# A four-layer trunk on eight cores: the last feed-forward stage in three parts, its down weights held on chip, and another order of the first loads

## The chip, the cores and the metric

The kernel runs on the eight cores of one Trainium2 chip. Each core does one sequence of the batch by itself: 2048 tokens of 1024 channels; no core waits for another, but all read from the same chip's memory. The metric is the device time of the slowest core in microseconds (us), as the median of several executions.

## The reference

Four layers; even ones mix tokens by a causal convolution, odd ones by trailing means. Each mixer is followed by a SwiGLU feed-forward, and both by a layer norm over the 1024 channels of `alpha * x + sublayer(x)`.

```
D_FF = 2816; CONV_WIDTH = 31; POOL_WINDOWS = (2, 4, 8, 16)

def conformer_conv(x, w_in, b_in, w_dw, b_dw, ln_g, ln_b, w_out, b_out):
    h = jnp.einsum('bsd,de->bse', x, w_in) + b_in          # (B, S, 2D)
    val, gate = jnp.split(h, 2, axis=-1)
    h = val * jax.nn.sigmoid(gate)
    h = lax.conv_general_dilated(h, w_dw, ...) + b_dw      # causal, depthwise, width 31
    h = jax.nn.silu(layer_norm(h, ln_g, ln_b))
    return jnp.einsum('bsd,de->bse', h, w_out) + b_out

def swiglu(x, w_gate, w_up, w_down):
    h = jax.nn.silu(x @ w_gate) * (x @ w_up)
    return h @ w_down

def reference(x, ...):
    for i in range(DEPTH):
        mix = conformer_conv(x, ...) if i % 2 == 0 else multiscale_pool(x, ...)
        x = layer_norm(alpha * x + mix, ln1_g[i], ln1_b[i])
        x = layer_norm(alpha * x + swiglu(x, ...), ln2_g[i], ln2_b[i])
    return x
```

## The kernel before, in words

Channels lie on the 128 partitions (eight groups, index `c`), tokens in the free dimension, in four blocks of 512 (index `q`). Two neighbouring blocks make a pair (`pr`; `h` is the block within it). `R` holds the residual stream in float32 for all tokens, `xT` the bf16 copy that the matmuls read (one half for each pair), `hT` the hidden values of one half of the feed-forward (11 groups of 128 of the 2816), `Y` the convolution's or the means' values of one block.

**Order of the work.** For each layer and pair there is a mixer stage and a feed-forward stage. Every operation is entered in a list by `S.op` with the keys it reads and writes, an estimated duration and sometimes a boost. `S.plan` runs a small model of the five queues (TensorE, ScalarE, VectorE, GpSimd, SyncE), takes in each the ready operation of the longest remaining chain plus boost, and so fixes one order for each engine. On the chip each engine works down its list and waits on semaphores, also where the model had an operation come earlier. DMAs are issued by GpSimd (weights, which are cast from float32 to bf16 on the way) and by SyncE (x, constants, the convolution's scratch, the output).

**Weights** go through two rings: `wF` with four slots for the feed-forward, `wM` with three for the mixers. A `load` is entered when a slot's work is done and is for four (three) slots further on.

**Feed-forward** (`ffn_stage`), in two halves `hf` of the hidden size. For each of 11 groups `jj` one 512 KB load brings gate and up weights; for each of the two blocks 8 matmuls go into one PSUM bank (gate) and 8 into another (up); ScalarE takes the silu, VectorE multiplies (line 527). Then for each `c` one 352 KB load brings down weights, 11 matmuls for each block follow, and VectorE adds the bank to `R` (line 493). In the very last half (`LAST`, `hf == 1`) the down projection does all eight `c` for block 2 and then all eight for block 3, with the eight down loads made twice.

**Norms.** `ln_acc` adds up values and squares over the eight channel groups (lines 400 to 405; squares on ScalarE, line 396), `ln_finish` has TensorE sum over the partitions with a matrix of 1/1024 in float32, then square root, reciprocal (line 426), and eight subtractions (429) and eight multiplications (431), which stand on VectorE except for block 2 of the last layer, where `norm` is `"pool"`: GpSimd. The last layer's scaling (`to_R`, line 445) is followed by a write of two channel groups to `y`.

**Convolution** (first layer, pair 0). `ins` multiplies by the input weights (`conv_in`), the gated result goes to scratch `ud` in memory and comes back shifted in four copies (`x4`); `conv_taps` builds a 128x1024 matrix from the taps on VectorE (line 584, into `w4`, two buffers) for each block and channel group and multiplies 32 small matmuls. `conv_mid` is the inner norm, `conv_out` the output projection.

**The start.** All 16 loads of x (512 KB each, line 717) are issued on SyncE in block order, the constants among them; `first_cast` makes `xT` (ScalarE, line 726) and scales `R` (VectorE, line 729). Three mixer weight loads are made at once, the second and third after the second and third load of block 0 (`("R", 2, 0)`, `("R", 4, 0)`). The first four feed-forward loads are entered when the scratch of block 0 has been written. All matmuls are recorded at line 813.

Of the kernel before, what the change touches and what calls it, by code (L numbers as in the profile page):

```python
# [8 lines left out]
AF = mybir.ActivationFunctionType  # L9
# [216 lines left out]
def build(layers):  # L226
# [17 lines left out]
    with es:  # L244
# [33 lines left out]

        def rq(c, q):
            return R[:, c, q * NT:(q + 1) * NT]  # L280
# [73 lines left out]
        for pr, L in order:  # L354
            for hf in range(2):
                for jj in range(HJ):
                    fseq.append((("gu", pr, L, hf, jj), wgu_d[L][hf * HJ + jj], 2048))
                for _ in range(2 if (pr, L) == LAST and hf == 1 else 1):
                    for c in range(8):
                        fseq.append((("d", pr, L, hf, c), wd_d[L][hf * 8 + c], HJ * 128))  # L360
# [23 lines left out]
        def sums(st):  # L384
            if st < 2:
                return lnS[:, st, :], lnQ[:, st, :], [("LS", st)], [("LQ", st)]
            return (hT32[:, 8, :], hT32[:, 9, :], [("HT", 8, 0), ("HT", 8, 1)], [("HT", 9, 0), ("HT", 9, 1)])

        def ln_acc(st, c, z, zkeys, z_first=None):
            s_, q_, sk, qk = sums(st)  # L390
            if c == 0:
# [4 lines left out]
            S.op("act", lambda e: e.activation(out=lnX[:, i, :], in_=z, func=AF.Square),  # L396
                 reads=zkeys, writes=[("LX", i)], dur=0.65)
            if c == 1:
                z0, k0 = z_first
                S.op("dve", lambda e: e.tensor_tensor(out=s_, in0=z0, in1=z, op=ALU.add),  # L400
                     reads=list(k0) + list(zkeys), writes=sk, dur=DV)
            else:
                S.op("dve", lambda e: e.tensor_tensor(out=s_, in0=s_, in1=z, op=ALU.add),  # L403
                     reads=sk + list(zkeys), writes=sk, dur=DV)
            S.op("dve", lambda e: e.tensor_tensor(out=q_, in0=q_, in1=lnX[:, i, :], op=ALU.add),  # L405
                 reads=qk + [("LX", i)], writes=qk, dur=DV)

        def ln_finish(st, tiles, banks, out, norm="dve"):

            bm, bq = banks  # L410
            s_, q_, sk, qk = sums(st)

            def mm(e):
                e.matmul(ps[:, bm, :], onesm, s_, start=True, stop=True)
                return e.matmul(ps[:, bq, :], onesm, q_, start=True, stop=True)
            S.op("pe", mm, reads=sk + qk + [("C0",)], writes=[("PS", bm), ("PS", bq)], dur=1.75)
            i = flip("lnX")
            S.op("act", lambda e: e.activation(out=lnX[:, i, :], in_=ps[:, bm, :], func=AF.Square),
                 reads=[("PS", bm)], writes=[("LX", i)], dur=0.65)
            S.op("act", lambda e: e.activation(out=s_, in_=ps[:, bm, :], func=AF.Copy),  # L420
                 reads=[("PS", bm)], writes=sk, dur=0.65)
            S.op("dve", lambda e: e.tensor_tensor(out=q_, in0=ps[:, bq, :], in1=lnX[:, i, :], op=ALU.subtract),
                 reads=[("PS", bq), ("LX", i)], writes=qk, dur=DV)
            S.op("act", lambda e: e.activation(out=q_, in_=q_, func=AF.Sqrt, bias=EPS, scale=1.0),
                 reads=qk, writes=qk, dur=0.7, table="sqrt")
            S.op("dve", lambda e: e.reciprocal(out=q_, in_=q_), reads=qk, writes=qk, dur=3.4)  # L426
            for c in range(8):
                z, zk = tiles[c]
                S.op(norm, lambda e, z=z: e.tensor_tensor(out=z, in0=z, in1=s_, op=ALU.subtract),  # L429
                     reads=list(zk) + sk, writes=zk, dur=DV if norm == "dve" else 1.3)  # L430
                S.op(norm, lambda e, z=z: e.tensor_tensor(out=z, in0=z, in1=q_, op=ALU.mult),  # L431
                     reads=list(zk) + qk, writes=zk, dur=DV if norm == "dve" else 1.3)
                out(c)

        def r_tiles(q):
            return [(rq(c, q), [("R", c, q)]) for c in range(8)]

        def to_xT(c, q, g, b):
# [490 lines left out]
```

How the kernel before makes its waits and increments, by code:

```python
        def run(name, e):  # L818
            for waits, fn, inc in S.ops[name]:
                waits = list(waits)
                fused = None
                if fn is not None and waits:
                    fused = waits.pop()
                for sk, val in waits:
                    e.wait_ge(sems[sk], val)
                if fn is not None:
                    if name == "pe":
                        px = FirstIns(e)
                        ins = fn(px)
                        first = px.first
                    else:
                        ins = fn(e)
                        first = ins
                    if fused is not None:
                        first._wait_ge(sems[fused[0]], fused[1])
                    ins.then_inc(sems[inc[0]], inc[1])
```

## Time and profile before

| | us |
|---|---|
| median of three runs (lowest, highest) | 2504.61 (2503.14, 2520.57) |
| the profiled execution | 2510.31 |
| its span on the slowest core (core 5) | 2507.8 |
| spans of the other cores | 2478.4 to 2504.2 |
| TensorE busy on core 5 | 2397.4 |
| VectorE, ScalarE, GpSimd busy | 1666.7, 1091.8, 223.0 |

The span is the time from the first to the last instruction of a core in that execution; all rows below are of core 5. A busy matmul row is pipelined: its mean duration (380 ns for 512 columns) is longer than the distance from one to the next.

### The profile page before, as it was taken

What the parts mean: (1) busy time and instruction counts of PE and PEld (TensorE: products, weight loads), DVE (VectorE), ACT (ScalarE), POOL (GpSimd) and SP (SyncE); (2) the same over time, 40 slices, a digit from 0 to 9 for tenths busy, and PEclk for the clock granted to TensorE, in tenths of its full rate; (3) what the DMA queues carried; (4) which work ended last, traced back from release to release, by engine and by line L of the source; (5) the groups of instructions that cost most, each with busy time, mean ns of one, the idle gap of its engine ahead of it and who ended that gap; (6) DMA issues with size and microseconds to landing.
All of it is one profiled execution on the core that took longest, in us unless ns stands there. A gap on an engine that the chain in (4) does not pass through costs nothing.

```text
span 2507.8 us, 32014 instructions; the slowest of 8 cores (2478.4 to 2507.8 us)
## 1 busy us (share of the span) xinstructions
PE 2397.4 (96%) x12320; PEld 1067.7 (43%) x12320; DVE 1666.7 (66%) x2357; ACT 1091.8 (44%) x1606; POOL 223.0 (9%) x404
## 2 busy tenths in 40 slices
PE   4897899999999999999999999999999999999994
PEld 1342344444444444444444444444444444444441
DVE  3369678548875886644775826875887588665237
ACT  4345545415362535264364554453536253524013
POOL 0000000010100010000100000001010000000013
PEclk9998899999999999999999999999999999999997
DMA  8896566544444354458664477755354534446554
GB/s 207 146 166 112 92 103 100 92 75 71 80 77 79 66 93 69 80 98 150 106 103 72 82 125 126 127 90 79 67 83 66 82 63 77 68 79 133 83 85 107
DMA packets 110374, 241.68 MB, mean 96 GB/s; under 512 B 11792, under 2 KB 52752, under 8 KB 110224
## 3 DMA queue, kind: packets, MB, share of 16 engines
q0 software_dynamic: 55296, 179.07, 43.9%
q1 hardware_dynamic: 54928, 60.58, 11.9%
q8 instruction: 98, 1.61, 0.3%
q14 instruction: 52, 0.43, 0.1%
HBM read 401.87 MB, written 16.78 MB: 167 GB/s over the span
## 4 chain that ended last, share of the span: by engine, by line
PE 88%; issue 3%; DMA 3%; DVE 3%; SPq 1%; ACT 1%; POOL 0%; ACTq 0%; DVEq 0%; POOLq 0%
PE ps L813 88%; SPq L717 1%; DMA ud<-sb_ust 1%; DMA sb_R<-x 1%; DVE sb_lnQ L405 1%; DMA sb_wM<-win 1%; DMA sb_x<-ud 0%; DVE sb_lnQ L426 0%; DVE sb_R L429 0%; DVE sb_R L431 0%; ACT sb_xT L440 0%; ACT sb_hT L617 0%; ACT sb_R L445 0%; DVE sb_ust L572 0%; SPq L595 0%
## 5 line engine op out<-in xcount | busy, mean ns | idle before, releaser
L813 PE MATMUL ps<-sb_xT,sb_wF 128*128 128x512 bf16 x5632 | 1235.8, 380 | 9.1 <-ACT sb_xT L440 9.1
L813 PEld LDWEIGHTS ps<-sb_xT,sb_wF 128*128 128x128 bf16 x5632 | 549.5, 98 | 690.8 <-issue 30.3
L813 PE MATMUL ps<-sb_hT,sb_wF 128*128 128x512 bf16 x2816 | 618.3, 379 | 0.0
L527 DVE TENSOR_TENSOR sb_hT<-ps,sb_sgF 128x512 bf16<-128x512 f32 x352 | 241.2, 685 | 367.9 <-PE ps L813 364.2
L524 ACT ACTIVATE sb_sgF<-ps 128x512 f32<-128x512 f32 x352 | 210.2, 597 | 540.0 <-PE ps L813 517.0
L813 PEld LDWEIGHTS ps<-sb_hT,sb_wF 128*128 128x128 bf16 x2816 | 274.4, 98 | 337.5 <-issue 9.9
L396 ACT ACTIVATE sb_lnX<-sb_R 128x512 f32<-128x512 f32 x224 | 139.6, 628 | 365.8 <-DVE sb_R L493 206.5
L493 DVE TENSOR_TENSOR sb_R<-sb_R,ps 128x512 f32<-128x512 f32 x256 | 175.4, 686 | 161.7 <-PE ps L813 161.4
L813 PE MATMUL ps<-sb_xT,sb_wM 128*128 128x512 bf16 x1024 | 235.2, 388 | 40.0 <-ACT sb_xT L726 26.6
L445 ACT ACTIVATE sb_R<-sb_R,sb_cst 128x512 f32<-128x512 f32 x256 | 193.8, 804 | 31.6 <-DVE sb_R L431 31.3
L405 DVE TENSOR_TENSOR sb_lnQ<-sb_lnQ,sb_lnX 128x512 f32<-128x512 f32 x266 | 195.5, 735 | 5.9 <-ACT sb_lnX L396 3.6
L338 POOL DMA_DIRECT2D sb_wF<-wgu x176 | 92.9, 528 | 1088.1 <-PE ps L813 1075.0
L813 PEld LDWEIGHTS ps<-sb_xT,sb_wM 128*128 128x128 bf16 x1024 | 99.6, 100 | 173.7 <-ACT sb_xT L726 27.1
L429 DVE TENSOR_TENSOR sb_R<-sb_R,sb_lnS 128x512 f32<-128x512 f32 x240 | 153.8, 682 | 0.0
L431 DVE TENSOR_TENSOR sb_R<-sb_R,sb_lnQ 128x512 f32<-128x512 f32 x240 | 152.8, 683 | 0.0
L813 PE MATMUL ps<-sb_x,sb_w 128*32 128x512 bf16 x2048 | 127.0, 391 | 20.3 <-DMA sb_x<-ud 13.4
L813 PE MATMUL ps<-sb_Y,sb_wM 128*128 128x512 bf16 x576 | 135.9, 379 | 0.0
L338 POOL DMA_DIRECT2D sb_wF<-wd x136 | 71.9, 528 | 714.3 <-PE ps L813 714.1
L403 DVE TENSOR_TENSOR sb_lnS<-sb_lnS,sb_R 128x512 f32<-128x512 f32 x186 | 129.2, 694 | 3.6
L572 DVE SCALAR_TENSOR_TENSOR sb_ust<-sb_tgt,sb_vbt 128x512 bf16<-128x512 f32 x64 | 44.1, 689 | 127.4 <-ACT sb_tgt L568 97.1
L426 DVE RECIPROCAL sb_lnQ<-sb_lnQ 128x512 f32<-128x512 f32 x38 | 127.1, 3344 | 0.0
L440 ACT ACTIVATE sb_xT<-sb_R,sb_cst 128x512 bf16<-128x512 f32 x160 | 119.0, 803 | 2.3 <-DVE sb_R L431 2.3
(76 smaller groups left out, 1299.6 us busy)
## 6 DMA issues: line engine op xcount, KB each, us to landing
sb_wF<-wgu POOLq DMA_DIRECT2D x176, 512.0 KB, 5.8
sb_wF<-wd POOLq DMA_DIRECT2D x136, 352.0 KB, 4.5
sb_x<-ud SPq DMA_DIRECT2D x192, 135.0 KB, 6.9
sb_wM<-win POOLq DMA_DIRECT2D x32, 512.0 KB, 8.4
sb_wM<-wout POOLq DMA_DIRECT2D x32, 512.0 KB, 6.3
sb_R<-x SPq DMA_DIRECT2D x16, 512.0 KB, 18.6
ud<-sb_ust SPq DMA_DIRECT2D x64, 128.0 KB, 7.2
y<-sb_R SPq DMA_DIRECT2D x16, 512.0 KB, 3.5
```

Source lines behind the costliest of these rows:

```text
L338: S.op("pool", lambda e: e.dma_start(out=self.buf[:, slot, 0:width], in_=ap), reads=after, writes=[(self.name, slot)], dma=f"d_{self.name} ...
L396: S.op("act", lambda e: e.activation(out=lnX[:, i, :], in_=z, func=AF.Square), reads=zkeys, writes=[("LX", i)], dur=0.65)
L403: S.op("dve", lambda e: e.tensor_tensor(out=s_, in0=s_, in1=z, op=ALU.add), reads=sk + list(zkeys), writes=sk, dur=DV)
L405: S.op("dve", lambda e: e.tensor_tensor(out=q_, in0=q_, in1=lnX[:, i, :], op=ALU.add), reads=qk + [("LX", i)], writes=qk, dur=DV)
L426: S.op("dve", lambda e: e.reciprocal(out=q_, in_=q_), reads=qk, writes=qk, dur=3.4)
L429: S.op(norm, lambda e, z=z: e.tensor_tensor(out=z, in0=z, in1=s_, op=ALU.subtract), reads=list(zk) + sk, writes=zk, dur=DV if norm == "dve ...
L431: S.op(norm, lambda e, z=z: e.tensor_tensor(out=z, in0=z, in1=q_, op=ALU.mult), reads=list(zk) + qk, writes=zk, dur=DV if norm == "dve" el ...
L445: S.op("act", lambda e: e.activation(out=rq(c, q), in_=rq(c, q), func=AF.Identity, bias=b, scale=g), reads=[("R", c, q), ("C0",)] + keys, ...
L493: S.op("dve", lambda e: e.tensor_tensor(out=rq(c, q), in0=rq(c, q), in1=ps[:, b, :], op=ALU.add), reads=[("PS", b), ("R", c, q)], writes=[ ...
L524: S.op("act", lambda e, bg=bg, i=i: e.activation(out=sgF[:, i, :], in_=ps[:, bg, :], func=AF.Silu), reads=[("PS", bg)], writes=[("SG", i)] ...
L527: S.op("dve", lambda e, bu=bu, i=i, jj=jj, h=h: e.tensor_tensor(out=hT[:, jj, h * NT:(h + 1) * NT], in0=ps[:, bu, :], in1=sgF[:, i, :], op ...
L813: r = self.e.matmul(*a, **k)
```

## The change

Six things are changed.

1. In the last half of the last feed-forward stage the order is: for block 2 all 11 gate and up groups and then its down projection, then the same for block 3. So the gate and up weights are loaded twice. The down projection and the norm of block 3 are done in two parts of 256 tokens (`part` 0 and 1, each with its own mean, reciprocal, scaling and writes of half the size; the parts use halves of the same sum buffers).
2. The eight down weights of that half are loaded once, by loads of their own, into `xT` of pair 0 (five) and `Y` (three), which have no use any more, and both blocks read them there.
3. No norm stands on GpSimd; block 2's is on VectorE as the others.
4. At the start SyncE loads only blocks 0 and 1 of x. Blocks 2 and 3 are loaded by GpSimd, entered when the scratch of channel groups 1 and 3 of block 0 has been written, and cast after that. The second and third mixer weight load wait for the last load of block 0 and for the second of block 1.
5. In the first layer the convolution matrices of block 0 are built in the four slots of `wF` (two in a slot) and used again for block 1, which builds none.
6. So the first four feed-forward loads come after the taps of block 1.

```diff
@@ fseq
+                gu = [(("gu", pr, L, hf, jj), wgu_d[L][hf * HJ + jj], 2048) for jj in range(HJ)]
+                if (pr, L) == LAST and hf == 1:
+                    fseq += gu + gu
+                    continue
@@ sums
+            p = st[1]
+            return (lnS[:, 1, p * NH:(p + 1) * NH], lnQ[:, 1, p * NH:(p + 1) * NH], [("LS", 1, p)], [("LQ", 1, p)])
+        def width(st):
+            return NH if isinstance(st, tuple) else NT
@@ ln_finish
-                S.op(norm, lambda e, z=z: e.tensor_tensor(out=z, in0=z, in1=s_, op=ALU.subtract),
+                S.op("dve", lambda e, z=z: e.tensor_tensor(out=z, in0=z, in1=s_, op=ALU.subtract),
...
+        def span(q, part=None):
+            return (q * NT, (q + 1) * NT) if part is None else (q * NT + part * NH, q * NT + (part + 1) * NH)
@@ ffn_stage
+            def down(c, h, w, wk, part=None):
+                lo, hi = span(q, part)
+                n = hi - lo
...
+                        ins = e.matmul(ps[:, b, 0:n], w[:, jj * 128:(jj + 1) * 128], hT[:, jj, at:at + n],
+                                       start=(jj == 0), stop=(jj == HJ - 1))
...
+            def up(hf, jj, h, slot):
...
+                if (pr, L) == LAST and hf == 1:
+                    held = []
+                    for c in range(8):
+                        if c < 5:
+                            lo = c * HJ * 128
+                            w = xT[:, 0].rearrange("p k n -> p (k n)")[:, lo:lo + HJ * 128]
...
+                        else:
+                            k = 2 * (c - 5)
+                            w = Yb[:, k:k + 2, :].rearrange("p k n -> p (k n)")[:, 0:HJ * 128]
+                            ks = [("Y", k), ("Y", k + 1)]
+                        S.op("pool", lambda e, w=w, c=c: e.dma_start(out=w, in_=wd_d[L][hf * 8 + c]),
+                             writes=ks, dma=f"d_held{c}", dur=0.6, size=128 * HJ * 128 * 4)
+                        held.append((w, ks))
+                    for h in range(2):
+                        for jj in range(HJ):
+                            up(hf, jj, h, ringF.get(("gu", pr, L, hf, jj)))
+                            ringF.load()
+                        for part in ((None,) if h == 0 else (0, 1)):
+                            for c in range(8):
+                                down(c, h, *held[c], part)
+                    continue
@@ conv_taps
+            if L == 0 and q < 2:
+                wt = wF[:, c // 2, (c % 2) * 1024:(c % 2 + 1) * 1024].rearrange("p (m k) -> p m k", k=32)
+                wk = [("WF", c // 2)]
...
+            if not (L == 0 and q == 1):
+                S.op("dve", lambda e: e.tensor_tensor(
+                    out=wt, in0=sel32.unsqueeze(1).to_broadcast([128, 32, 32]),
@@ mixer_stage, first layer, pair 0
-                    if c == 3:
-                        for q in (2, 3):
-                            first_cast(q)
+                    if c in (1, 3):
+                        q = 2 if c == 1 else 3
+                        first_load(q, "pool", [("UD", L, c, q0)])
+                        first_cast(q)
...
-                for _ in range(NWF):
-                    ringF.load([("UD", L, 7, q0)])
...
+                for _ in range(NWF):
+                    ringF.load()
                 conv_mid(q1, L, FREE, Y_HT)
@@ end of the list
-        for q in range(4):
+        for q in range(2):
             first_load(q)
         consts()
         ringM.load()
-        ringM.load([("R", 2, 0)])
-        ringM.load([("R", 4, 0)])
+        ringM.load([("R", 6, 0)])
+        ringM.load([("R", 2, 1)])
...
-        ln2(2, DEPTH - 1, 0, (6, 7), "pool")
-        ln2(3, DEPTH - 1, 1, (6, 7))
+        ln2(2, DEPTH - 1, 0, (6, 7))
+        ln2(3, DEPTH - 1, (1, 0), (4, 5), 0)
+        ln2(3, DEPTH - 1, (1, 1), (6, 7), 1)
```

The estimate for issuing a load of x changes from 1.45 to 0.65 us, and block 3's keys in `R` and in the sums are split in two; the rest of the diff follows from these.

## Rows read from the trace of the kernel before

**Rows 1.** The page's 40 slices: TensorE's busy tenths.

```profile
PE   4897899999999999999999999999999999999994
```

**Rows 2.** Busy time by stretch: stretch and length, busy us of each engine, granted clock, DMA share, GB/s.

```profile
0.00:80.00 80.00, 46.52 (x204) 19.15 (x208) 25.19 (x60) 33.49 (x55) 4.83 (x12) 0.91 0.86 190
80.00:130.00 50.00, 39.80 (x324) 16.46 (x316) 18.85 (x29) 18.13 (x27) 4.22 (x8) 0.92 0.91 155
130.00:195.00 65.00, 65.00 (x504) 27.63 (x501) 46.51 (x64) 35.92 (x54) 4.23 (x8) 0.98 0.93 159
195.00:250.00 55.00, 37.11 (x148) 15.26 (x147) 49.48 (x74) 31.75 (x47) 3.69 (x7) 0.89 0.61 114
2428.00:2468.00 40.00, 39.89 (x181) 17.76 (x179) 31.19 (x34) 10.57 (x16) 18.21 (x23) 1.00 0.77 118
```

**Rows 3.** Timeline, TensorE, start: time, duration, instructions, idle before and its releaser.

```profile
22.37 9.32 PE L813 MATMUL ps<-sb_xT,sb_wM 128*128 128x512 bf16 x32 [22.37 <-ACT sb_xT L726]
...
58.48 20.22 PE L813 MATMUL ps<-sb_xT,sb_wM 128*128 128x512 bf16 x80 [6.87 <-ACT sb_vbt L565]
...
126.55 3.60 PE L813 MATMUL ps<-sb_x,sb_w 128*32 128x512 bf16 x32 [8.26 <-DMA sb_x<-ud]
...
249.24 3.19 PE L813 MATMUL ps<-sb_xT,sb_wF 128*128 128x512 bf16 x8 [9.06 <-ACT sb_xT L440]
...
273.42 3.61 PE L813 MATMUL ps<-sb_x,sb_w 128*32 128x512 bf16 x32 [6.86 <-DVE sb_w L584]
```

**Rows 4.** The chain that ended last, one of its pieces.

```profile
33.93 21.99 DMA sb_R<-x
```

**Rows 5.** Timeline of all engines at the end.

```profile
2427.94 23.99 PE L813 MATMUL ps<-sb_hT,sb_wF 128*128 128x512 bf16 x110
...
2428.63 0.69 DVE L527 TENSOR_TENSOR sb_hT<-ps,sb_sgF 128x512 bf16<-128x512 f32 x1 [3.11 <-PE ps L813]
...
2453.48 14.41 PE L813 MATMUL ps<-sb_hT,sb_wF 128*128 128x512 bf16 x66
...
2463.07 13.91 DVE L405 TENSOR_TENSOR sb_lnQ<-sb_lnQ,sb_lnX 128x512 f32<-128x512 f32 x1
2466.63 9.79 POOL L431 TENSOR_TENSOR sb_R<-sb_R,sb_lnQ 128x512 f32<-128x512 f32 x8
...
2484.94 2.05 PE L813 MATMUL ps<-sb_lnS,sb_cst 128*128 128x512 f32 x2 [17.05 <-DVE sb_lnQ L405]
...
2491.35 3.35 DVE L426 RECIPROCAL sb_lnQ<-sb_lnQ 128x512 f32<-128x512 f32 x1
...
2498.16 4.90 DVE L431 TENSOR_TENSOR sb_R<-sb_R,sb_lnQ 128x512 f32<-128x512 f32 x8
2498.88 5.76 ACT L445 ACTIVATE sb_R<-sb_R,sb_cst 128x512 f32<-128x512 f32 x8 [7.03 <-DVE sb_R L431]
```

**Rows 6.** Groups by line and form: busy us, mean ns, idle before and releasers.

```profile
L813 PEld LDWEIGHTS ps<-sb_hT,sb_wF 128*128 128x128 bf16 x2816 | 274.4, 98 | 337.5 <-issue 9.9 <-DVE sb_R L429 0.4 <-DVE sb_lnQ L405 0.4
...
L584 DVE TENSOR_TENSOR sb_w<-sb_cst 128x1024 bf16<-128x1024 f32 x64 | 77.0, 1210 | 53.0 <-PE ps L813 53.0
...
L314 DVE TENSOR_TENSOR sb_cst<-sb_cst,sb_fx 128x8 f32<-128x8 f32 x2 | 0.3, 167 | 0.1
```

**Rows 7.** DMA issues, 0 to 130 us: count, size of one, median us to landing.

```profile
sb_R<-x SPq DMA_DIRECT2D x16, 512.0 KB, 18.6
sb_wM<-win POOLq DMA_DIRECT2D x12, 512.0 KB, 12.0
ud<-sb_ust SPq DMA_DIRECT2D x18, 128.0 KB, 9.8
sb_wF<-wgu POOLq DMA_DIRECT2D x4, 512.0 KB, 22.6
...
sb_x<-ud SPq DMA_DIRECT2D x4, 135.0 KB, 23.3
```

**Rows 8.** Timeline, GpSimd, start: one weight issue of 0.53 us and one of 0.73.

```profile
41.55 0.53 POOL L338 DMA_DIRECT2D sb_wM<-win  x1 [20.89 <-PE ps L813]
45.00 0.73 POOL L338 DMA_DIRECT2D sb_wM<-win  x1 [2.93 <-PE ps L813]
```

More of the change, by code:

```diff
@@ L23 @@
 NP = 2 * NT
+NH = NT // 2
 UP = 32
@@ L277, in col, with RK @@
             return cst[:, o:o + n]
+        def RK(c, q, part=None):
+            if q < 3:
+                return [("R", c, q)]
+            return [("R", c, q, p) for p in ((0, 1) if part is None else (part,))]
         def rq(c, q):
@@ L355, in build @@
             for hf in range(2):
[L356 to L360, printed above, removed]
+                gu = [(("gu", pr, L, hf, jj), wgu_d[L][hf * HJ + jj], 2048) for jj in range(HJ)]
+                if (pr, L) == LAST and hf == 1:
+                    fseq += gu + gu
+                    continue
+                fseq += gu
+                for c in range(8):
+                    fseq.append((("d", pr, L, hf, c), wd_d[L][hf * 8 + c], HJ * 128))
         mseq = []
@@ L408, in ln_finish @@
-        def ln_finish(st, tiles, banks, out, norm="dve"):
+                     reads=sk + list(zkeys), writes=sk, dur=tt(n))
+            S.op("dve", lambda e: e.tensor_tensor(out=q_, in0=q_, in1=lnX[:, i, 0:n], op=ALU.add),
+                 reads=qk + [("LX", i)], writes=qk, dur=tt(n))
+        def ln_finish(st, tiles, banks, out):
             bm, bq = banks
             s_, q_, sk, qk = sums(st)
+            n = width(st)
             def mm(e):
-                e.matmul(ps[:, bm, :], onesm, s_, start=True, stop=True)
-                return e.matmul(ps[:, bq, :], onesm, q_, start=True, stop=True)
-            S.op("pe", mm, reads=sk + qk + [("C0",)], writes=[("PS", bm), ("PS", bq)], dur=1.75)
+                e.matmul(ps[:, bm, 0:n], onesm, s_, start=True, stop=True)
+                return e.matmul(ps[:, bq, 0:n], onesm, q_, start=True, stop=True)
+            S.op("pe", mm, reads=sk + qk + [("C0",)], writes=[("PS", bm), ("PS", bq)], dur=1.75 * n / NT)
@@ L479, in bank @@
                 return flip("fb", 4)
-            def down(hf, c, h, slot):
+            def down(c, h, w, wk, part=None):
                 b = bank()
                 q = 2 * pr + h
+                lo, hi = span(q, part)
+                n = hi - lo
+                at = lo - pr * NP
                 def mm(e):
@@ L487, in mm @@
                     for jj in range(HJ):
-                        ins = e.matmul(ps[:, b, :], wF[:, slot, jj * 128:(jj + 1) * 128],
-                                       hT[:, jj, h * NT:(h + 1) * NT], start=(jj == 0), stop=(jj == HJ - 1))
-                    return ins
-                S.op("pe", mm, reads=[("WF", slot)] + [("HT", jj, h) for jj in range(HJ)],
-                     writes=[("PS", b), ("FSEQ",)], dur=HJ * PE_MM)
-                S.op("dve", lambda e: e.tensor_tensor(out=rq(c, q), in0=rq(c, q), in1=ps[:, b, :], op=ALU.add),
-                     reads=[("PS", b), ("R", c, q)], writes=[("R", c, q)], dur=DV, boost=EVICT)
@@ L647, in pool_head @@
             S.op("dve", lambda e: e.tensor_copy(out=xh[:, q % 2, :, :], in_=R[:, :, (q + 1) * NT - PP:(q + 1) * NT]),
-                 reads=[("R", c, q) for c in range(8)], writes=[("XH", q % 2)], dur=0.25)
+                 reads=[k for c in range(8) for k in RK(c, q)], writes=[("XH", q % 2)], dur=0.25)
             W = NT + PP
```

170 lines of the change are left out of this document (86 added, 84 removed).

## The prediction

> **What bounds the kernel now.** I read the page's forty slices first, to find where TensorE is not full [rows 1]: the first five or so and the last one; between them it never falls under 9 tenths. So only the start (to about 310 us) and the end can give anything, and a change to work in the middle is worth nothing unless it breaks that. Then the table by stretch [rows 2], for the second limit in each: from 0 to 195 us the DMA engines are busy 0.86 to 0.93 of the time, from 195 to 250 us VectorE is busy 49.5 of 55 us, and in the last 40 us (below) VectorE and GpSimd finish norms. Then TensorE's rows with their waits at the start [rows 3]: 22.37 us before the first matmul, 6.87 us at 58 us, 8.26 us at 126 us, 9.06 us at 249 us and 6.86 us at 273 us. The chain of work that ended last goes through one 22 us piece that is the load of x [rows 4].
>
> The end reads like this [rows 5]. The last matmul of the down projection ends at 2453.48 + 14.41 = 2467.9 us; the span ends at 2507.8, so the tail is 39.9 us. In it one VectorE addition to the sum of squares lasts 13.91 us (its like take 0.69) exactly while GpSimd runs the 16 tensor operations of token block 2's norm, whose last eight end at 2476.4. TensorE then waits 17.05 us for that sum. Only after it come two pairs of mean matmuls (the first 2.05 us), a reciprocal of 3.35 us, the subtractions, eight multiplications (4.90 us), eight scalings and four writes of block 3.
>
> The profiled execution took 2510.3 us, its span 2507.8, so 2.5 us lie around it; the median of the three runs shown is 2504.6. I work out differences in the profiled execution and take them off the median.
>
> **The end, step by step.** *Removed:* the GpSimd norm, so the 13.2 us excess of the addition, and the backlog that it makes. Block 2's down projection now ends before block 3's 22 gate-and-up groups of 8 matmuls start, so its norm runs on VectorE under 176 matmuls, 176 x 0.218 = 38 us (0.218 is 14.41/66 [rows 5]); 16 operations of about 0.61 (4.90/8) and a reciprocal, 13 us, fit there beside 11 evictions of 0.69. Cost nothing; without that cover it would be 13 us.
> *New tail:* the last part is 256 tokens. No row has that width on VectorE; an 8-wide operation takes 0.167 us [rows 6] and a 512-wide one 0.69, so a straight line gives 0.42 for 256, about 0.34 back to back (half and whole of 0.69 are the bounds). After the last matmul: add 0.5, square and sums 1.0, mean matmuls 1.1 (half the columns of two pairs of 2.05 would be 2.0; these come after a break of 1.5 us in place of 17, so I take the clock as still up, and keep 2.0 as the bound), square and subtract 1.0, square root 0.6, reciprocal 1.7, seven remaining subtractions and eight multiplications 5.1, the last scaling 0.6, write and end 3.2 (as now from 2504.6 to 2507.8 [rows 5]): 14.8 us. The first part's norm (7.4 us of VectorE) competes with the second part's accumulation (8 us) inside 10.6 us of matmuls; some 3 us are left over, of which gaps in the chain take 2. New tail 15.5 us, bounds 14 to 20. Gain 39.9 - 15.5 = 24.4.
> *Added on TensorE:* (1) the down projection of block 3 becomes 176 matmuls of 256 columns instead of 88 of 512. No row shows that width. Below: exactly half, 0.109 each, 176 x 0.109 = 19.2 us, as the 88 x 0.218 now: 0. Above: no shorter than now, 176 x 0.218 = 38.4: 19.2 us. I take 0.12, since the weight load that has to fit under each matmul lasts 98 ns [rows 6]: 21.1, a loss of 1.9. (2) Twice (for block 2 and for block 3) a down projection starts right behind the last gate-and-up of its own block, so it waits for the eviction that now runs under the other block's matmuls: the eviction ends at 2429.32, the matmuls that could start went at 2427.94 [rows 5]: 1.4 each, 2.8 in all. (3) One more pair of 256-wide mean matmuls in the stream: 0.9. Together 5.6.
> *DMA:* gate and up weights are loaded twice (22 loads of 512 KB) and the down weights once. At the present end the engines move 118 GB/s at a busy share of 0.77 [rows 2], 153 GB/s when full, so 512 KB cost 3.4 us and each now feeds 16 matmuls, 3.5 us. That is full, but four are in the ring beforehand and four more come in under block 2's 19 us of down projection, so I cost it at nothing; without those eight it is bound by the load. The eight held loads (2.4 us each) are issued on GpSimd's queue ahead of ring loads, 19 us of a ring that holds three steps of 7 us: 0 to 3 us, and I take 0.
> The end: 24.4 - 5.6 = 18.8 us, bounds 2 (matmuls no shorter) to 23.
>
> The Trainium skill ("TensorE: Matmul & The Clock Gate", Back-to-back issue gap) gives 262 cycles for 256 columns, which at full clock is 109 ns: by it term (1) would be 0 and the end's gain 20.7; no row here shows it.
>
> **The start, step by step.** (a) The second and third weight loads now wait for later loads of x, so one 3.4 us load leaves the way of block 0: the first matmul at about 19 instead of 22.4. Gain 3.4, bounds 0 to 7. (b) Blocks 2 and 3 of x (eight loads of 512 KB) leave SyncE's queue, where writes and reads of the convolution scratch stand behind them, and VectorE and ScalarE no longer hold, at that point, casts that wait for them: the 22 us load in the chain [rows 4] goes, and with it the wait of 6.87 us and the 20.22 us that 80 matmuls then take in place of 17.5 [rows 3], part of them at 1.2 GHz (granted clock 0.91 from 0 to 80 us). Gain 9, bounds 4 to 10. What is late next is the weight ring, in (c). (c) The four early feed-forward loads take 22.6 us to land, and four scratch reads issued about then 23.3 [rows 7]; TensorE's wait of 8.26 us is for such a read, and the 32 matmuls after it take 3.60 us [rows 3], at least part of it at 1.2 GHz (granted clock 0.92 from 80 to 130 us [rows 2]): up to 1.8 lost there. The four loads (13.7 us of DMA) now come after block 1's taps. But the 4.2 MB of x that were moved now compete here: I credit 8, bounds 0 to 12. As a check: the DMA engines' work up to 130 us is 0.86 x 80 + 0.91 x 50 = 114 us; less 13.7 it is 100, so that point cannot come before about 106, a gain of at most 24; (a) to (c) make 20.4. (d) From 130 to 195 us TensorE is full and the DMA engines have 0.93 x 65 = 60.5 us of work; three of the four moved loads, 10.3 us, fall here: 70.8 in 65, a loss of 5.8, bounds 0 to 8. (e) Eight builds of convolution matrices of 1.21 us [rows 6] leave VectorE, which is what is late from 195 to 250: of 9.7 us I credit 3, bounds 0 to 8, because four of the builds stand early, where VectorE has room. (f) The 6.86 us wait at 273 us is for such a build; the first two of the next pair now have unused buffers. Credit 2, bounds 0 to 7.
> The start: 3.4 + 9 + 8 - 5.8 + 3 + 2 = 19.6, bounds about 6 to 30.
>
> New semaphore waits: on GpSimd's queue the loads of x wait until a scratch write has landed, with weight loads queued behind them. That is the second rival.
>
> Sum: 18.8 + 19.6 = 38.4 us; 2504.6 - 38.4 = 2466.
>
> **Rivals.** *The start is bound by bytes, not by order.* All the same bytes have to come before the first feed-forward stage, and eight cores load at once. For: shares of 0.86 to 0.93 up to 195 us [rows 2]. Against: waits that come from order (a cast that holds an engine, 23 us to land). Then (a) to (f) are worth about 4, and the time is 2504.6 - 18.8 - 4 = 2482.
> *The narrow matmuls cost as much as wide ones*: the weight load of 98 ns [rows 6] would have to lie in series with 256 columns. Against: in the stream now it lies under the matmul. 17 us more than I take, 2483.
> *GpSimd's queue holds back the weights; slower.* Behind each of two gates a weight load waits for the scratch write (9.8 us to land), four loads of x (18.6) and its own landing (12.0) [rows 7]: 40 us, against a ring that covers about two steps of 7 us and one tap, 16. That is 24 us of stall at each gate, 48, and (c) is lost, 8: 2466 + 56 = 2522. It turns slower than before from 15 us a gate (38.4 less 8, halved). Against: the 18.6 us are those of sixteen loads issued in a row; four alone are nearer 8.
> The Trainium skill ("SBUF — State Buffer", Who interferes with whom) speaks for this one: descriptors of a DMA issued by GpSimd are written by its cores, and they are kept out while VectorE works in a two-port mode; by its example (0.62 us becoming 3.1) eight loads would lose some 20 us, an estimate, and the sum would be 18 instead of 38. The trace has a small sign of it: a weight issue beside VectorE's casts took 0.73 us in place of 0.53 [rows 8].
>
> **How the numbers follow.** My forecast, both ends gaining: 0.64, its own range 2451 to 2480. Start bound by bytes: 0.18. Narrow matmuls no cheaper: 0.08. GpSimd's queue: 0.06. Something else: 0.04. The range 2450 to 2487 takes in the first three cases with their middles and leaves out the fourth. A measurement of this kernel tells about 1%, 25 us, from no change: faster than 2479.6 in nearly all of the forecast and under half of the next two, 0.75; within 1%, 0.20; slower, 0.05.
>
> **What would show it.** Right: no GpSimd tensor operation, no VectorE operation over 4 us at the end, 14 to 20 us between the last bf16 matmul and the end; first matmul near 19 us, no wait of TensorE near 58 us, feed-forward weights landing after 150 us; the first feed-forward matmul near 230 instead of 249. Wrong: 256-wide matmuls spaced 0.2 us; waits of TensorE for feed-forward weights in the last half; waits for input weights between 40 and 110 us; or the DMA share at 1.0 from 60 us on with the same waits moved. A tail over 25 us would mean that VectorE's leftover of the first part was mis-sized.

## The result, and the profile after

The changed kernel takes 2489.96 us (median of 7 executions) against 2509.24 of the kernel before on the same chip: a ratio of 0.9917, with a 95% interval from 0.9889 to 0.9945, so about 21 us faster. I had said 38 (2466 on the 2504.6 shown) with a range up to 2487. Here and below, ratios and their intervals leave out the executions in which a die ran at a lower granted clock, while medians take in all.

Two marks in the trace split every kernel that follows: the first feed-forward matmul (`ps<-sb_xT,sb_wF`) as the end of the start, and the stretch from it to the end of the span. Means of the eight cores of one profiled execution, the latest core in brackets:

| us | before | after |
|---|---|---|
| first matmul | 21.7 | 20.5 |
| first feed-forward matmul | 244.6 (253.1) | 235.4 (247.0) |
| from there to the end of the span | 2252.9 | 2239.4 |
| last bf16 matmul to the end (lowest to highest core) | 39.8 to 40.6 | 21.4 to 22.5 |
| span | 2497.5 (2507.8) | 2474.8 (2494.4) |

So the start gave 9.2 where (a) to (e) make 17.6, and the rest 13.5 where the end and (f) make 20.8.

The page of the changed kernel, TensorE's slices, answering to [rows 1]: the last slice is fuller (6 for 4), the first ones hardly.

```profile
PE   5887899999999999999999999999999999999996
```

The table by stretch of its slowest core (columns as in [rows 2]). From 195 to 250 us VectorE is as full as before; from 130 to 195 the DMA share rose from 0.93 to 0.99 and TensorE, full there before, lost 6.7 us, in the two waits at 141 and 169 us of the timeline below.

```profile
0.00:80.00 80.00, 48.03 (x211) 19.96 (x212) 26.73 (x58) 29.57 (x48) 8.50 (x18) 0.91 0.80 170
80.00:130.00 50.00, 46.28 (x341) 19.07 (x340) 21.26 (x36) 23.80 (x40) 4.70 (x8) 0.93 0.87 168
130.00:195.00 65.00, 58.28 (x465) 24.36 (x464) 35.54 (x52) 32.28 (x48) 5.29 (x10) 0.95 0.99 163
195.00:250.00 55.00, 39.58 (x159) 16.46 (x158) 50.81 (x75) 35.16 (x50) 4.23 (x8) 0.89 0.75 129
```

The timeline of TensorE there. Against [rows 3] the wait of 6.87 us at 58 us is gone, but one of 6.69 stands at 74, for an input weight; the 8.26 for a scratch read has become 3.72 at 110; the 9.06 at 249 is 8.44 at 247; the 6.86 at 273 is still 6.86. The waits at 141 and 169 us are new.

```profile
21.92 6.03 PE L867 MATMUL ps<-sb_xT,sb_wM 128*128 128x512 bf16 x16 [21.92 <-ACT sb_xT L777]
...
73.92 12.53 PE L867 MATMUL ps<-sb_xT,sb_wM 128*128 128x512 bf16 x48 [6.69 <-DMA sb_wM<-win]
...
109.82 3.60 PE L867 MATMUL ps<-sb_x,sb_wF 128*32 128x512 bf16 x32 [3.72 <-DMA sb_x<-ud]
...
141.04 1.91 PE L867 MATMUL ps<-sb_x,sb_wF 128*32 128x512 bf16 x32 [1.60 <-DMA sb_x<-ud]
...
169.32 3.60 PE L867 MATMUL ps<-sb_x,sb_wF 128*32 128x512 bf16 x32 [5.12 <-ACT sb_hT L659]
...
246.97 3.59 PE L867 MATMUL ps<-sb_xT,sb_wF 128*128 128x512 bf16 x8 [8.44 <-ACT sb_xT L463]
...
272.38 3.61 PE L867 MATMUL ps<-sb_x,sb_w 128*32 128x512 bf16 x32 [6.86 <-DVE sb_w L635]
```

The new wait at 74 us, which seven of the eight cores have (2.5 to 6.7 us), is explained by three more views. First GpSimd's timeline: its queue waits 5.77 us for a scratch write, then issues the four loads of block 2 of x, and the next input weight only behind them, at 54.11.

```profile
51.27 2.85 POOL L768 DMA_DIRECT2D sb_R<-x  x4 [5.77 <-DMA ud<-sb_ust]
54.11 0.57 POOL L344 DMA_DIRECT2D sb_wM<-win  x1
...
78.97 2.85 POOL L768 DMA_DIRECT2D sb_R<-x  x4 [12.75 <-DMA ud<-sb_ust]
```

Then the chain that ended last. In place of the piece of [rows 4] it goes over the scratch write, that issue, and the weight's 19.67 us to landing:

```profile
43.01 7.97 DMA ud<-sb_ust
...
51.27 1.35 POOL sb_R L768 x2
...
54.11 19.67 DMA sb_wM<-win
```

And the DMA view from 0 to 130 us: busy tenths in slices of 3.25 us, GB/s, and the two kinds of loads on GpSimd's queue. From 32.5 to 39 us the engines stand still, in the stretch that has most to load; the other cores have such a hole there too.

```profile
DMA  1899999997004989589999998999999779861898
GB/s 11 188 194 226 224 184 240 286 250 160 2 0 39 200 131 209 134 182 158 265 299 167 162 173 183 188 266 94 212 251 167 123 145 207 186 164 35 125 161 185
...
sb_wM<-win POOLq DMA_DIRECT2D x13, 512.0 KB, 12.1
...
sb_R<-x POOLq DMA_DIRECT2D x8, 512.0 KB, 13.8
```

The end, answering to [rows 5]. No operation is stretched: the longest of VectorE is a reciprocal of 1.75. The last bf16 matmul ends at 2473.0, but the second part's mean matmuls come 3.66 us later, with part 0's reciprocal and subtractions in between, and the last multiplications are sixteen: part 0's eight stand among them. ScalarE's sixteen scalings start with them and end 3.0 us after them, at 2491.9.

```profile
2452.76 6.16 PE L867 MATMUL ps<-sb_hT,sb_xT 128*128 128x256 bf16 x55 [0.94 <-DVE sb_hT L544]
...
2465.63 3.77 PE L867 MATMUL ps<-sb_hT,sb_xT 128*128 128x256 bf16 x33
...
2469.23 3.77 PE L867 MATMUL ps<-sb_hT,sb_Y 128*128 128x256 bf16 x33
...
2474.57 1.75 DVE L445 RECIPROCAL sb_lnQ<-sb_lnQ 128x256 f32<-128x256 f32 x1
...
2476.51 2.09 DVE L448 TENSOR_TENSOR sb_R<-sb_R,sb_lnS 128x256 f32<-128x256 f32 x6
2476.65 0.70 PE L867 MATMUL ps<-sb_lnS,sb_cst 128*128 128x256 f32 x2 [3.66 <-DVE sb_lnQ L423]
...
2479.86 1.74 DVE L445 RECIPROCAL sb_lnQ<-sb_lnQ 128x256 f32<-128x256 f32 x1
2481.52 2.02 DVE L448 TENSOR_TENSOR sb_R<-sb_R,sb_lnS 128x256 f32<-128x256 f32 x6
2483.47 5.44 DVE L450 TENSOR_TENSOR sb_R<-sb_R,sb_lnQ 128x256 f32<-128x256 f32 x16
2483.91 7.97 ACT L469 ACTIVATE sb_R<-sb_R,sb_cst 128x256 f32<-128x256 f32 x16 [4.53 <-DVE sb_R L450]
```

### The profile page after: what moved, and what is told of

Its sections match the earlier page's. It is cut to its first block, busy times and chain, and to the rows that moved or that the text cites. A ratio compares the mean times of both kernels' runs of the same rounds, so it can differ in the third digit from the quotient of the medians.

```text
span 2494.4 us, 32256 instructions; the slowest of 8 cores (2462.0 to 2494.4 us)
## 1 busy us (share of the span) xinstructions
PE 2399.3 (96%) x12412; PEld 1077.8 (43%) x12412; DVE 1656.9 (66%) x2405; ACT 1097.0 (44%) x1627; POOL 210.9 (8%) x399
## 4 chain that ended last, share of the span: by engine, by line
PE 90%; DMA 5%; DVE 2%; ACT 1%; SPq 1%; issue 1%; POOL 0%; ACTq 0%; DVEq 0%
PE ps L867 90%; DMA sb_x<-ud 2%; DMA ud<-sb_ust 2%; DMA sb_R<-x 1%; DMA sb_wM<-win 1%; SPq L646 0%; ACT sb_R L469 0%; DVE sb_lnQ L445 0%; DVE sb_R L448 0%; SPq L768 0%; DVE sb_R L450 0%; ACT sb_xT L463 0%; ACT sb_hT L668 0%; DVE sb_lnQ L423 0%; DVE sb_hT L448 0%
## 5 line engine op out<-in xcount | busy, mean ns | idle before, releaser
L867 PE MATMUL ps<-sb_hT,sb_wF 128*128 128x512 bf16 x2640 | 579.9, 379 | 0.0
L414 ACT ACTIVATE sb_lnX<-sb_R 128x512 f32<-128x512 f32 (+1 forms) x231 | 140.9, 614 | 355.7 <-DVE sb_R L523 204.2
L523 DVE TENSOR_TENSOR sb_R<-sb_R,ps 128x512 f32<-128x512 f32 (+1 forms) x264 | 176.9, 670 | 165.2 <-PE ps L867 164.0
L469 ACT ACTIVATE sb_R<-sb_R,sb_cst 128x512 f32<-128x512 f32 (+1 forms) x264 | 195.7, 790 | 29.1 <-DVE sb_R L450 28.8
L423 DVE TENSOR_TENSOR sb_lnQ<-sb_lnQ,sb_lnX 128x512 f32<-128x512 f32 (+1 forms) x273 | 183.2, 671 | 4.3 <-ACT sb_lnX L414 2.0
L448 DVE TENSOR_TENSOR sb_R<-sb_R,sb_lnS 128x512 f32<-128x512 f32 (+1 forms) x256 | 159.7, 666 | 0.0
L450 DVE TENSOR_TENSOR sb_R<-sb_R,sb_lnQ 128x512 f32<-128x512 f32 (+1 forms) x256 | 158.4, 666 | 0.0
L421 DVE TENSOR_TENSOR sb_lnS<-sb_lnS,sb_R 128x512 f32<-128x512 f32 (+1 forms) x192 | 128.9, 671 | 3.6
L445 DVE RECIPROCAL sb_lnQ<-sb_lnQ 128x512 f32<-128x512 f32 (+1 forms) x39 | 127.3, 3263 | 0.0
L867 PE MATMUL ps<-sb_x,sb_w 128*32 128x512 bf16 x1536 | 95.0, 391 | 10.2 <-DVE sb_w L635 6.9
```

What stands on the lines that cost most here:

```text
L414: S.op("act", lambda e: e.activation(out=lnX[:, i, 0:n], in_=z, func=AF.Square), reads=zkeys, writes=[("LX", i)], dur=0.65)
L448: S.op("dve", lambda e, z=z: e.tensor_tensor(out=z, in0=z, in1=s_, op=ALU.subtract), reads=list(zk) + sk, writes=zk, dur=tt(n))
L450: S.op("dve", lambda e, z=z: e.tensor_tensor(out=z, in0=z, in1=q_, op=ALU.mult), reads=list(zk) + qk, writes=zk, dur=tt(n))
L469: S.op("act", lambda e: e.activation(out=R[:, c, lo:hi], in_=R[:, c, lo:hi], func=AF.Identity, bias=b, scale=g), reads=RK(c, q, part) + [( ...
L523: S.op("dve", lambda e: e.tensor_tensor(out=R[:, c, lo:hi], in0=R[:, c, lo:hi], in1=ps[:, b, 0:n], op=ALU.add), reads=[("PS", b)] + RK(c, ...
L867: r = self.e.matmul(*a, **k)
```

## The experiments

My theory after this: the start fell short because block 2 of x waits for a scratch write, which idles the DMA engines and then puts 2 MB ahead of a weight in one queue. The rival is the one on record, that the bytes bound the start whatever their order. Each edit below is shown against the kernel that its text names, and cut to the lines that matter.

**The two ends apart.** One kernel has the start of before (loads, casts, convolution matrices, first feed-forward loads) and the end of the changed kernel; the other the reverse. The core of the first, against the changed kernel, and under it that of the second:

```diff
-        for q in range(2):
+        for q in range(4):
             first_load(q)
-        ringM.load([("R", 6, 0)])
-        ringM.load([("R", 2, 1)])
+        ringM.load([("R", 2, 0)])
+        ringM.load([("R", 4, 0)])
```

```diff
-        ln2(2, DEPTH - 1, 0, (6, 7))
-        ln2(3, DEPTH - 1, (1, 0), (4, 5), 0)
-        ln2(3, DEPTH - 1, (1, 1), (6, 7), 1)
+        ln2(2, DEPTH - 1, 0, (6, 7), "pool")
+        ln2(3, DEPTH - 1, 1, (6, 7))
```

> The end of the change alone, the start as before. The first feed-forward matmul stays where it was (mean over the eight cores 244.6 us), and the stretch from it to the end of the span shrinks as in the changed kernel, from a mean of 2252.9 to some 2238, with a tail of 21 to 22 us after the last bf16 matmul. So 14 to 15 us off, near 2494 from 2509. The rival: the end gives little by itself on the slowest core, because new waits in the middle (seen on two cores of the changed kernel) belong to it: then the stretch stays near 2245 and the time near 2501.

Measured: 2490.68, ratio 0.9942 (0.9925 to 0.996); first feed-forward matmul at 245.8, from there 2236.2.

> The start of the change alone, the end as before. By the trace of the changed kernel the first feed-forward matmul comes at a mean of 235 us in place of 244.6, with the latest core near 247, so 6 to 9 us off: 2500 to 2503 from 2509, and a tail of 39.9 us. By the prediction, which gave the start 19.6 us, it would be 225 and 2489. A first feed-forward matmul still at 244 would mean that the start gave nothing and the gain seen was chance.

Measured: 2501.78, ratio 0.9989 (0.9966 to 1.0011); 235.6 (latest core 255.7), from there 2251.4. The end alone is worth 14.5 us in time and 16.7 in the trace; the start alone, 9 us in the mean of the cores, does not show in the time of the slowest.

**Block 2 of x without the wait.** Its four loads stay on GpSimd, but are entered ahead of the casts and wait only for the last load of block 1. The edit is against the changed kernel. Block 3 still waits for the scratch of group 3, as in the changed kernel (the expectation has group 1; the edit does not change that).

```diff
+                first_load(2, "pool", [("R", 6, 1)])
                 first_cast(q0)
...
                         q = 2 if c == 1 else 3
-                        first_load(q, "pool", [("UD", L, c, q0)])
+                        if q == 3:
+                            first_load(q, "pool", [("UD", L, c, q0)])
```

> The changed kernel, but the loads of block 2 of x wait only for the last load of block 1, and those of block 3 for the scratch of channel group 1 in place of 3. Theory of the gate: in the changed kernel the DMA engines stand nearly idle from 32 to 39 us because block 2 waits for the scratch write (51 us), and its 2 MB then lie ahead of the input weights; with the early load the wait of 6 to 7 us for input weights near 73 us falls under 3, and the first feed-forward matmul comes at a mean of 229 to 231 in place of 235: time 4 to 6 us under the changed kernel. Theory of bytes: the engines are full over the start as a whole, the wait only moves, and the mean stays at 234 to 236.

Measured: 2472.43, ratio 0.9874 (0.9859 to 0.989); first feed-forward matmul at 224.9 (latest 234.0), from there 2236.5. The same bytes, 10.5 us earlier: the rival of bytes falls. In the mean of the cores TensorE's waits ahead of that matmul sum up to 42.9 us against 50.7, and 4.2 of these 7.8 are waits for input weights (5.6 to 1.4). In its DMA view (slices of 3.25 us) the hole is gone, and in TensorE's timeline no wait stands where it was; the 48 matmuls that took 12.53 us behind the wait take 10.53 (its slowest core):

```profile
DMA  1799999997899989999698999996264389899889
```

```profile
39.72 22.65 PE L869 MATMUL ps<-sb_xT,sb_wM 128*128 128x512 bf16 x103
62.30 1.91 PE L869 MATMUL ps<-sb_x,sb_wF 128*32 128x512 bf16 x32
64.14 10.53 PE L869 MATMUL ps<-sb_xT,sb_wM 128*128 128x512 bf16 x48
```

**The same wait on the other queue.** The changed kernel, with blocks 2 and 3 of x issued by SyncE behind the same two scratch writes.

```diff
-                        first_load(q, "pool", [("UD", L, c, q0)])
+                        first_load(q, "sp", [("UD", L, c, q0)])
```

> The changed kernel, but blocks 2 and 3 of x are issued by SyncE in place of GpSimd, with the same gates. If it is GpSimd's queue that holds the input weights back (first come, first served behind four loads of x), the wait near 73 us falls under 3 and the first feed-forward matmul comes at a mean of 229 to 231. If it is the bytes, the wait stays at 5 to 7 and the mean at 234 to 236. If SyncE's scratch writes and reads suffer behind the gate, waits for scratch of 3 to 10 us appear between 80 and 140 us and the mean goes to 238 to 245.

Measured: 2479.57, ratio 0.9902 (0.9884 to 0.9919); 234.0 in the mean. The wait for input weights near 73 us is gone on every core, but the hole of the DMA engines at about 30 to 36 us stays, and other operations now wait. ScalarE, and VectorE behind it, stand for block 2 of x, whose casts come ahead of the convolution's gated values in their lists, and TensorE then waits for those values, on all eight cores (5.9 us in the mean, 0.2 with block 2 early). The timelines of core 1:

```profile
64.66 1.15 ACT L777 ACTIVATE sb_xT<-sb_R 128x512 bf16<-128x512 f32 x2 [5.91 <-DMA sb_R<-x]
...
71.00 6.23 PE L867 MATMUL ps<-sb_xT,sb_wM 128*128 128x512 bf16 x16 [4.68 <-ACT sb_vbt L609]
```

The slowest core has scratch reads to wait for as well (its view of waits, TensorE, 0 to 240 us: sum, times, longest). Only 4.4 us of these, at 92 and 98 us, come within 30 us of loads of x on SyncE; the other 10.9 come after 160 us, some 90 us behind the last of those:

```profile
PE ps L867 <- DMA sb_x<-ud: 15.3, 5, 8.4
```

So moving the wait to the other queue gives the start almost nothing: the loads start as late, and the queue only decides who waits for them.

**Block 3 early too.** The kernel with block 2 early; blocks 2 and 3 now each wait only for the last load of the block before.

```diff
                 first_load(2, "pool", [("R", 6, 1)])
+                first_load(3, "pool", [("R", 6, 2)])
...
-                        if q == 3:
-                            first_load(q, "pool", [("UD", L, c, q0)])
```

> The kernel with block 2 of x early, and block 3 early too: it waits only for block 2's last load, so it is issued one weight load later than block 2. If only the idle stretch of the DMA engines mattered, which block 2 already fills, block 3's 2 MB now come before the input weights of channel groups 4 and 5, and TensorE waits 3 to 8 us for those near 60 us: first feed-forward matmul at a mean of 228 to 231 in place of 224.9. If earlier is better as such, the mean is 220 to 224 and the time 2 to 4 us lower.

Measured: 2471.71, ratio 0.9875 (0.9854 to 0.9897); 228.0 in the mean: no different in time from block 2 alone. Four megabytes in a row do delay the weights, as the wait on its slowest core shows, though by far less than the second rival's 24 us:

```profile
PE ps L868 <- DMA sb_wM<-win: 7.8, 2, 4.4
```

**The feed-forward loads and builds back.** Block 2 early, with `conv_taps` of before (a build for each block, in `w4`) and so the four feed-forward loads after block 0's scratch.

```diff
+                for _ in range(NWF):
+                    ringF.load([("UD", L, 7, q0)])
...
-                for _ in range(NWF):
-                    ringF.load()
                 conv_mid(q1, L, FREE, Y_HT)
```

> The kernel with block 2 of x early, but with the convolution matrices built for each block in their own two buffers and the four feed-forward loads after the scratch of block 0, as before the change. The prediction credited the move of these loads with 8 us, took 5.8 back later and gave the saved builds 3 to 5: together the mean of the first feed-forward matmul should go from 224.9 to 230 to 233, with waits of TensorE for scratch reads of 5 to 10 us between 100 and 140 us. The rival, that bytes only change places, says 224 to 227.

Measured: 2481.94 in the one execution that can be compared, so no ratio and no interval. First feed-forward matmul at 233.1 (latest 243.3) against 224.9: the moved loads and the saved builds are worth 8.2 us together (7 to 10 against the four kernels that share the start with block 2 early). Waits that the early block 2 had not, or 0.6 us of the second (slowest cores):

```profile
PE ps L862 <- DMA sb_x<-ud: 8.7, 2, 6.3
PE ps L862 <- ACT sb_vbt L609: 8.7, 3, 6.2
```

**The tail: part 0's norm first.** Block 2 early, with a higher boost for part 0's sums and norm.

```diff
+        S.boost = MIX + 1.0
         ln2(3, DEPTH - 1, (1, 0), (4, 5), 0)
+        S.boost = MIX
```

> The kernel with block 2 of x early, with one microsecond of boost for the norm of the first 256 tokens of the end, so that its eight multiplications stand before the subtractions of the second part instead of all sixteen multiplications at the very end. VectorE has the same work; if the tail of 22.2 us is VectorE's work alone, it stays at 22. If ScalarE's sixteen scalings, which now start only with the multiplications, end the tail, it falls to 19.5 to 20.5.

Measured: 2470.94, ratio 0.9866 (0.984 to 0.9892); tail 21.0 against 22.2, from the first feed-forward matmul 2235.0 against 2236.5. The order of VectorE's leftover is worth a little over 1 us, not 2. VectorE ends 16.8 us behind the last bf16 matmul in both kernels; it is ScalarE's last scaling that comes at 18.5 in place of 19.75, on every core. So the scalings did end the tail.

**One part.** Block 2 early, the last block's down projection and norm in one part of 512.

```diff
-                        for part in ((None,) if h == 0 else (0, 1)):
+                        for part in (None,):
...
-        ln2(3, DEPTH - 1, (1, 0), (4, 5), 0)
-        ln2(3, DEPTH - 1, (1, 1), (6, 7), 1)
+        ln2(3, DEPTH - 1, 1, (6, 7))
```

> The kernel with block 2 of x early, with the last block's down projection and norm in one part of 512 tokens. From the rows of the kernel before: after the last bf16 matmul add, square and sums 2.2, mean matmuls 1.9, square, subtract, root 2.2, reciprocal 3.35, some 14 operations of 0.61 left 8.5, scaling 0.8, write 3.2: a tail of 22 us if VectorE has nothing left over, so the split would be worth next to nothing (0 to 1 us); by the prediction's sum, which had the split tail at 15.5, it would be worth 6. The stretch from the first feed-forward matmul to the end: 2236 to 2238, or 2242.

Measured: 2472.41, ratio 0.9872 (0.9842 to 0.9903); tail 23.2 to 24.1, from the first feed-forward matmul 2236.3. The two parts win 1.6 us behind the last matmul and give it back ahead of it: they are worth nothing. What gains at the end is either that GpSimd has no norm or that block 2 comes first. The next two tell these apart.

**The norm moved, the order kept.** The kernel before, with one edit:

```diff
-        ln2(2, DEPTH - 1, 0, (6, 7), "pool")
+        ln2(2, DEPTH - 1, 0, (6, 7))
```

> The kernel before with one edit: block 2's last norm stands on VectorE in place of GpSimd; order, loads and start as before. From the first feed-forward matmul to the end took 2252.9 us before and 2236.3 with block 2 finished first (mean of the eight cores), and one part of 512 did as well as two of 256. Theory A, the end's gain is the addition of 13.9 us that GpSimd's tensor operations stretch: without them that stretch takes about 2238, so nearly the whole gain, and the tail falls to about 25 us. Theory B, the gain is that block 2's projection and norm come 40 us earlier, under matmuls: here block 2's norm (13 us of VectorE) meets block 3's evictions in the last 20 us of matmuls, and some 6 to 10 us of it come behind them: 2243 to 2249, tail 30 to 36.

Measured: 2497.54, ratio 0.9964 (0.9933 to 0.9996); from the first feed-forward matmul 2245.3, tail 33.2 to 36.2. That is 7.6 us of the 16.4, and theory B's numbers. On its slowest core the last matmuls are done by 2461.4, TensorE waits 4.00 us for the sums, and VectorE ends with two blocks' multiplications, sixteen of them:

```profile
2465.41 2.05 PE L813 MATMUL ps<-sb_lnS,sb_cst 128*128 128x512 f32 x2 [4.00 <-DVE sb_lnQ L405]
...
2475.09 4.24 DVE L429 TENSOR_TENSOR sb_R<-sb_R,sb_lnS 128x512 f32<-128x512 f32 x7
2479.24 9.72 DVE L431 TENSOR_TENSOR sb_R<-sb_R,sb_lnQ 128x512 f32<-128x512 f32 x16
```

**The order changed, the norm on GpSimd.** The kernel with one part, block 2's last norm on GpSimd again (its `norm` argument comes back with it):

```diff
-        ln2(2, DEPTH - 1, 0, (6, 7))
+        ln2(2, DEPTH - 1, 0, (6, 7), None, "pool")
```

> The kernel with block 2 of x loaded early and the last block in one part of 512, but with block 2's last norm on GpSimd again; it now runs under block 3's gate and up matmuls, 20 us or more before block 3's sums. Theory A, GpSimd's tensor operations stretch VectorE's wherever they run, but here 16 of them end before the tail, under matmuls that wait for evictions only: from the first feed-forward matmul to the end 2236 to 2240, the tail still 24. Theory B, the stretched operations of VectorE (evictions among them) hold TensorE: a wait of TensorE for an eviction of 5 us or more, and 2241 or more.

Measured: 2471.47, ratio 0.9832 (0.9703 to 0.9962, wide); from the first feed-forward matmul 2237.2 against 2236.3, tail 23.2 to 24.8. With block 2 first it hardly matters which engine has its norm. The timeline of core 0, GpSimd and VectorE at once, and under them TensorE without a break:

```profile
2391.64 2.50 POOL L448 TENSOR_TENSOR sb_R<-sb_R,sb_lnS 128x512 f32<-128x512 f32 x2
...
2405.03 3.73 POOL L450 TENSOR_TENSOR sb_R<-sb_R,sb_lnQ 128x512 f32<-128x512 f32 x3
```

```profile
2391.73 3.35 DVE L445 RECIPROCAL sb_lnQ<-sb_lnQ 128x512 f32<-128x512 f32 x1 [0.70 <-ACT sb_lnQ L443]
...
2407.67 0.69 DVE L544 TENSOR_TENSOR sb_hT<-ps,sb_sgF 128x512 bf16<-128x512 f32 x1 [2.76 <-PE ps L868]
```

```profile
2388.41 28.87 PE L868 MATMUL ps<-sb_xT,sb_wF 128*128 128x512 bf16 x130
```

## Why the prediction was wrong

The step that failed is in the start: the semaphore waits on GpSimd's queue stood in the sum at nothing, as "the second rival" alone, and (b) at its full 9. The early block 2 shows what the waits cost: 10.5 us in the mean of the cores and 13 on the latest. It is also a sign of being wrong that the prediction named, waits for input weights between 40 and 110 us. With them away, the start gains 19.7 where (a) to (e) make 17.6.

**The start.** Kernels that share a start agree on the first feed-forward matmul: 244.6, 245.8 and 245.5 with that of before, 235.4 and 235.6 with the changed one, 222.8 to 226.2 in the four with block 2 early. (a) mis-sized: the first matmul came 1.2 us earlier, not 3.4. (b) The wait at 58 us went as said, and the one at 74 us took its place. Nor did the casts stop holding an engine: between 38 and 110 us ScalarE's casts waited 6.3 us for x in the mean of the cores, against 4.8 before and 3.1 with block 2 early. If the 8.2 of (c) to (e) and the 1.2 of (a) are taken from the 9.2 measured, nothing is left for (b), and from the 19.7 some 10 (a difference of runs, and the terms need not simply add). (c), (d) and (e) together make 5.2 in the sum and measured 8.2; for (d) the stretch from 130 to 195 us speaks, where the DMA share is 0.99 and TensorE stands 6.7 us, but that the moved loads are the cause is not shown. Of these 1.6 are for a scratch read; the 5.12 are for an eviction that ScalarE made late, behind an operation that waited for VectorE, and VectorE was late after 11.19 us for a scratch write to land:

```profile
159.29 0.69 DVE L616 SCALAR_TENSOR_TENSOR sb_ust<-sb_tgt,sb_vbt 128x512 bf16<-128x512 f32 x1 [11.19 <-DMA ud<-sb_ust]
...
167.43 0.69 ACT L609 ACTIVATE sb_vbt<-ps,sb_cst 128x512 f32<-128x512 f32 x1 [3.09 <-DVE sb_ust L616]
```

(f) is 0: the same build is waited for, 6.86 us.

**The end** was right in its mechanism and sized too high: 13.5 in the changed kernel's mean, 16.4 by the 2236.5 of the early block 2, against 18.8. The tail is the mis-sized term: 22.2 for 15.5, since VectorE's leftover of part 0 was 3 us in my sum and is over twice that: behind the last bf16 matmul stand its reciprocal of 1.75, seven of its subtractions (2.09/6 each, 2.4) and its eight multiplications (5.44/16 each, 2.7), 6.9 together. Two smaller terms add to it. ScalarE's last scaling ends 3.0 us behind VectorE's last multiplication, where the sum had 0.6. And the second part's mean matmuls, for which the sum took the clock as still up (1.1 us), took 2.1 us at a granted clock of 0.50 (1.2 GHz) after TensorE had stood 3.65 us. So it was on six of the eight cores of the changed kernel; the row is of the early block 2, its slowest core:

```profile
2450.36 1.22 PE L869 MATMUL ps<-sb_lnS,sb_cst 128*128 128x256 f32 x2 [3.65 <-DVE sb_lnQ L423]
```

The prediction named the leftover as a way to fail, but put its mark at a tail of 25. So the tail gave 17.7 of its 24.4, and what came on TensorE cost some 1.3 of its 5.6. The narrow matmuls cost less than I took: 33 start within 3.60 us (2465.63 to 2469.23), 0.109 each, so term (1) is 0, as the Trainium skill ("TensorE: Matmul & The Clock Gate", Back-to-back issue gap) has it. The two eviction waits came to 2.0 on the slowest core of the early block 2, forecast 2.8, and no wait for a feed-forward load was over 1.1 us on any core of any kernel here.

What I had not seen is which part of the change carries the gain: finishing block 2 first. With that order neither the split nor the engine of the norm matters (2236.3 to 2237.2); in the old order moving the norm is worth 7.6 of the 16.4. I had put all of these into one tail. The order has the held down weights and the gate and up weights loaded twice in it, and no run takes these apart; but in the kernel before TensorE waited at most 0.3 us for a down weight on any core, so holding them had little to win by itself.

The other 3 us between 13.5 and 16.4 are cores 0, 1 and 7 of the changed kernel, where the stretch behind the start took 2240.9 to 2247.4: on core 1 TensorE waits there 4.8 us more for the gated values of the convolution and 3.4 for scratch reads, which core 2 does not. Two cores of the kernel with the wait on SyncE have it too (2240.2 and 2244.0), and no core of a kernel with block 2 early (at most 2238.8). Why these cores and not others stays open.

**The rivals.** "Bound by bytes" gave 2482 and "the narrow matmuls" 2483, both nearer to the result than the forecast, and both for a wrong reason: the same bytes came 10.5 us earlier, and 33 narrow matmuls started within 3.60 us. The second rival had the right mechanism and the wrong price: the weight landed 19.67 us after its issue where I had 18.6 for the loads of x and 12.0 for its own landing, and the waits for input weights sum up to 8.9 us on the slowest core, under the 15 a gate from which it turns slower. My estimate of 20 us, worked out from an example of the Trainium skill ("SBUF — State Buffer", A bandwidth-pool intuition that's wrong (but worth ruling out)), a load issued by GpSimd that takes 3.1 us beside VectorE in place of 0.62, does not show: eight loads of x took GpSimd 5.70 us to issue, 0.71 each beside 0.53 for most weights, which is 1.4 us more in all.

The kernels with block 2 early and the new end measure alike: 0.9866 with part 0's norm first, 0.9874 with block 2 early alone, 0.9875 with block 3 early too, 0.9872 with one part, and 0.9832 with a wide interval with GpSimd's norm. None can be told from another.

## What to carry to other kernels

A gate that spreads the first loads must open before the loads ahead of it have landed; otherwise, as here, it idles the DMA engines first and then throws its bytes in front of whatever stands next in that queue. Price a moved load by the queue it joins: what stands behind it, and when its gate opens, in microseconds of the trace. At the end of a kernel ask first which block's norm can lie under another block's matmuls; splitting the last block does nothing while VectorE, not the matmuls, has the leftover.

## What the runs showed of the hardware

GpSimd's tensor operations do not slow VectorE as such. In the kernel before, the addition that took 13.91 us beside them [rows 5] has both inputs in SBUF, and so has one that took 1.97; their like take 0.69. All eight cores have both. A reciprocal and two evictions, which read one input from PSUM, kept their times beside the same operations:

```profile
2456.78 1.97 DVE L403 TENSOR_TENSOR sb_lnS<-sb_lnS,sb_R 128x512 f32<-128x512 f32 x1
...
2458.68 3.34 DVE L426 RECIPROCAL sb_lnQ<-sb_lnQ 128x512 f32<-128x512 f32 x1
2459.29 7.38 POOL L429 TENSOR_TENSOR sb_R<-sb_R,sb_lnS 128x512 f32<-128x512 f32 x6
2461.94 1.21 DVE L493 TENSOR_TENSOR sb_R<-sb_R,ps 128x512 f32<-128x512 f32 x2
```

With block 2 first and its norm on GpSimd, the evictions beside it took their 0.69 and a reciprocal its 3.35. The Trainium skill ("SBUF — State Buffer", Who interferes with whom) says just that: a VectorE instruction with two inputs in SBUF contends with a GpSimd instruction that reads SBUF, and one with at most one SBUF input, outside the two-port modes, does not. The trace agrees in all of these rows. The prediction had the long addition beside all sixteen of GpSimd's operations; it stands beside the later ones alone, from 2463.1 us on, and why it took 13.91 and the other 1.97 is not shown.
